# The odd layer's input projection in 21 slabs instead of 22, with four of the first group's slabs on half of the columns

**Profiler page.** The page is one execution under the profiler, slowest core; times in us unless marked ns, Lnnn a source line. Parts: engine busy times, 40 slices in busy tenths (PEclk is TensorE's granted clock), DMA queues, the critical chain, the costliest instruction groups (busy, mean ns, idle before and its releaser), DMA issues.

```text
span 2653.0 us, 40770 instructions
## 1 busy us (share of the span) xinstructions
PE 2498.9 (94%) x15830; PEld 2198.8 (83%) x15830; DVE 1483.4 (56%) x2335; ACT 1209.5 (46%) x1956; POOL 1456.6 (55%) x2070
## 2 busy tenths in 40 slices
PE   8999999999999998999999988799699998999997
PEld 7999887888888788989889864666577787999997
DVE  2333576343575587653467548988854545553345
ACT  3211355343443534454544456575596734333233
POOL 3322677565676954444477878433344455555554
PEclk9999999999999999999999999899899998999998
DMA  3111222223323221222134231455112232222222
GB/s 139 41 41 48 88 87 89 95 94 97 95 68 114 80 82 61 83 67 83 62 98 141 96 96 44 145 178 170 42 56 98 65 105 80 88 81 95 88 87 82
DMA packets 97068, 235.51 MB, mean 89 GB/s; under 512 B 11434, under 2 KB 32458, under 8 KB 96490
## 3 DMA queue, kind: packets, MB, share of 16 engines
q1 hardware_dynamic: 85344, 210.95, 24.7%
q10 hardware_dynamic: 11530, 21.94, 2.3%
HBM read 219.40 MB, written 13.45 MB: 88 GB/s over the span
## 4 chain that ended last, share of the span: by engine, by line
PE 30%; DVE 12%; ACT 3%; POOL 3%; issue 2%; DMA 0%; ACTq 0%; DVEq 0%; POOLq 0%
PE PS L679 9%; PE PS L680 9%; PE PS L683 9%; DVE SC L2215 2%; DVE m8a L2217 2%; POOL WL L1582 1%; DVE cvA L1881 1%; PE PS L959 1%; DVE cvA L1879 1%; PE PS L853 1%; PE PS L944 1%; PE PS L930 1%; POOL SC L1641 0%; DVE ssc L2187 0%; DVE HLA L1999 0%
## 5 line engine op out<-in xcount | busy, mean ns | idle before, releaser
L1582 POOL TENSOR_TENSOR WL<-RAW,WH 128x256 fp32r<-128x256 f32 x1440 | 1147.1, 826 | 1130.3 <-ACT WH L1099 1130.1
L679 PE MATMUL PS<-XH,WH 128*128 128x272 f32 (+2 forms) x3312 | 1059.7, 330 | 29.5 <-DVE XL L1799 10.3
L680 PE MATMUL PS<-XL,WH 128*128 128x272 f32 (+2 forms) x3312 | 1043.0, 325 | 0.0
L683 PE MATMUL PS<-XH,WL 128*128 128x272 f32 (+2 forms) x3312 | 872.8, 326 | 2.2 <-POOL WL L1582 2.2
L679 PEld LDWEIGHTS PS<-XH,WH 128*128 128x128 f32 x3312 | 628.9, 190 | 101.2 <-issue 50.7
L1099 ACT ACTIVATE WH<-RAW 128x1024 fp32r<-128x1024 f32 (+2 forms) x400 | 388.5, 971 | 637.8 <-DMA RAW<-in_slabs 611.7
L680 PEld LDWEIGHTS PS<-XL,WH 128*128 128x128 f32 x3312 | 628.1, 190 | 40.1 <-issue 1.0
L683 PEld LDWEIGHTS PS<-XH,WL 128*128 128x128 f32 x3312 | 558.5, 189 | 44.8 <-POOL WL L1582 2.8
L679 PE MATMUL PS<-HH,WH 128*128 128x272 f32 (+1 forms) x880 | 263.6, 314 | 21.1 <-DVE HL L1999 18.5
L680 PE MATMUL PS<-HL,WH 128*128 128x272 f32 (+1 forms) x880 | 260.9, 311 | 0.0
L683 PE MATMUL PS<-HH,WL 128*128 128x272 f32 (+1 forms) x880 | 216.3, 311 | 0.0
(11 more groups left out here) (335 smaller groups left out, 3130.4 us busy)
## 6 DMA issues: line engine op xcount, KB each, us to landing
RAW<-in_slabs SPq DMA_DIRECT2D x272, 512.0 KB, 3.6
RAW<-in_slabs SPq DMA_DIRECT2D x96, 384.0 KB, 3.0
RAW<-in_slabs SPq DMA_DIRECT2D x32, 256.0 KB, 2.7
KP<-in_ck SPq DMA_DIRECT2D x16, 256.0 KB, 3.4
VP<-in_ck SPq DMA_DIRECT2D x16, 256.0 KB, 3.5
KP<-in_cv SPq DMA_DIRECT2D x16, 256.0 KB, 3.1
VP<-in_cv SPq DMA_DIRECT2D x16, 256.0 KB, 3.2
xb_rows<-spill ACTq DMA_DIRECT2D x8, 272.0 KB, 2.1
```

The source lines that it names most:

```text
L679: pe.matmul(o, WH[n % 3][:, k, :], hi(k)[:, c], start=first, stop=False)
L680: pe.matmul(o, WH[n % 3][:, k, :], lo(k)[:, c], start=False, stop=False)
L683: mm = pe.matmul(o, WL[n % 3][:, k, :], hi(k)[:, c], start=False, stop=last)
L1582: pool.tensor_tensor(WL[n % 3][:, rows, :], RAW[n % 3][:, rows, :], WH[n % 3][:, rows, :].bitcast(F32), ALU.subtract).then_inc(w_lo, 1)
```

**Starting point.**

| | before |
|---|---|
| median of 3 runs | 2656.95 us (2651.55, 2656.95, 2658.07) |
| profiled execution, first to last instruction | span 2653.0 us; its own device time is not listed apart from the three runs |
| TensorE matmul busy | 2498.9 us, 94% |
| weight loads of TensorE busy | 2198.8 us, 83% |
| VectorE, ScalarE, GpSimd busy | 56%, 46%, 55% |
| mean granted clock of TensorE | 0.975 |
| odd projection, GA | about 818 to 936 us of the span |
| odd projection, GB | about 1401 to 1531 us of the span |

**Reference program.**

```python
h = x @ w_in                                     # 1024 -> 2632 columns
q  = partial_rope(h[..., O_Q:O_K].reshape(n, t, N_HEADS, HEAD_DIM), pos)
k  = partial_rope(h[..., O_K:O_V].reshape(n, t, N_HEADS, HEAD_DIM), pos)
v  = h[..., O_V:O_QI].reshape(n, t, N_HEADS, HEAD_DIM)
qi = partial_rope(h[..., O_QI:O_KI].reshape(n, t, IDX_HEADS, IDX_DIM), pos)   # 512 columns
ki = partial_rope(h[..., O_KI:O_WI][:, :, None, :], pos)[:, :, 0]             # 64 columns
wi = h[..., O_WI:ODD_COLS]                                                    # 8 columns
...
dots  = relu(einsum('nthd,nsd->nths', qi, ki_all))
score = einsum('nth,nths->nts', wi, dots)
_, idx = lax.top_k(score, 256)                   # over the positions up to the query's own
```

**Patch.** The head weights (8 rows) and the indexer's key (64 columns, which the old slab held twice) come in one slab, loaded by two transfers of 64 columns each; ScalarE copies the key from the slab's upper 64 rows into both halves of the row buffer, and the head weights from its first 8 rows. In GA the four slabs of the indexer's queries are computed, copied and rotated on columns 256 to 511 only, and alternate with the four slabs of the keys. The steps beside the projection (products of the indexer, turning of the head weights, the rounds of the top-k, loads of pages) keep their places against the slabs' new numbers, except that the head weights of GB are turned at slab 8 of 21, where they were turned at slab 10 of 22.

```diff
-IN1_ORDER = (20, 21, 16, 17, 18, 19, 12, 13, 14, 15, 8, 9, 10, 11, 4, 5, 6, 7, 0, 1, 2, 3)
+SLAB_KI, SLAB_WI = 20, 21
+IN1_ORDER = ((ROWS_KI, 16, 12, 17, 13, 18, 14, 19, 15, *ROWS_Q, *ROWS_V, *ROWS_P),
+             (ROWS_KI, *ROWS_QI, *ROWS_K, *ROWS_Q, *ROWS_V, *ROWS_P))
+RANKED = slice(HALF // 2, HALF)
+HALF_ROWS = [I1A + i for i, s in enumerate(IN1_ORDER[GA]) if s in ROWS_QI]
...
-TOPA = dict(zip(range(I1A + 16, F0C + 26), [2] * 32))
+TOPA = dict(zip(range(I1A + 15, F0C + 26), [2] * 32))
...
-    if I1A + 7 <= n < I1A + 15:
-        return [2 * (n - I1A - 7)]
-    if I1B + 11 <= n < I1B + 15:
-        return [16 + 2 * (n - I1B - 11)]
+    if I1A + 6 <= n < I1A + 14:
+        return [2 * (n - I1A - 6)]
+    if I1B + 10 <= n < I1B + 14:
+        return [16 + 2 * (n - I1B - 10)]
...
         def chunks(n):
...
+            if n in HALF_ROWS:
+                return [(PS[:, 2 * (n % 2), RANKED], RANKED)]
             return spans(GROUP_OF[n], 2 * (n % 2))
...
             def load_slab(n):
...
-                sp.dma_start(RAW[n % 3][:, 0:kc, :], io["slabs"][SLAB_OF[n], :, 0:kc, :]).then_inc(loaded[n % 3], 16)
+                if n in I1:
+                    sp.dma_start(RAW[n % 3][:, :, 0:64], io["slabs"][IN1 + SLAB_WI, :, :, 0:64]).then_inc(loaded[n % 3], 16)
+                    sp.dma_start(RAW[n % 3][:, :, 64:P], io["slabs"][IN1 + SLAB_KI, :, :, 64:P]).then_inc(loaded[n % 3], 16)
+                else:
+                    sp.dma_start(RAW[n % 3][:, 0:kc, :], io["slabs"][SLAB_OF[n], :, 0:kc, :]).then_inc(loaded[n % 3], 16)
...
-                if t == 0:
-                    pe.wait_ge(roped, 7)
+                if t < 8:
+                    pe.wait_ge(roped, 3 + IN1_ORDER[GA].index(ROWS_QI[t // 2]))
...
-                if (i, end) == (5, 0):
+                if (i, end) == (4, 0):
                     weights_turn(GA)
...
-                if (n, end) == (I1B + 10, 0):
+                if (n, end) == (I1B + 8, 0):
                     weights_turn(GB)
...
+            def key_copied(n):
+
+                gr = GROUP_OF[n]
+                if gr == GB:
+                    act.wait_ge(ln_d, KD * 4)
+                act.wait_ge(mm_done, n + 1)
+                keys = slot(n)[64:128]
+                for half in (slice(64, 128), slice(0, 64)):
+                    act.activation(by_bank(row_of(gr, 0)[half, :], gr), keys, ACT.Copy)
+                act.activation(by_bank(wiT[gr][:, :], gr), slot(n, HEADS), ACT.Copy).then_inc(evac_done[n % 2], 1)
...
-            def rotate(gr, i, dst):
+            def rotate(gr, i, dst, cols=slice(None)):
...
-                if (n, end) == (I1B + 10, 1):
+                if (n, end) == (I1B + 8, 1):
                     weights_kept(GB)
```

More of the change, by code:

```diff
@@ L53 @@
 OUT1 = IN1 + 22
+N1 = 21
 UP1 = OUT1 + KD
@@ L71 @@
 I1A = F0B + BLOCK0
-F0C = I1A + 22
+F0C = I1A + N1
 O1A = F0C + FFN_SLABS - BLOCK0
 I1B = O1A + KD
-F1A = I1B + 22
+F1A = I1B + N1
 O1B = F1A + FFN_SLABS
@@ L80 @@
 PASSES = (F0A, F0B, F1A, F1B)
-IN1_ORDER = (20, 21, 16, 17, 18, 19, 12, 13, 14, 15, 8, 9, 10, 11, 4, 5, 6, 7, 0, 1, 2, 3)
-I_QI, I_K, I_Q, I_V, I_P = 2, 6, 10, 14, 18
-IN1_SLABS = [IN1 + s for s in IN1_ORDER]
+ROWS_P, ROWS_V, ROWS_Q, ROWS_K, ROWS_QI, ROWS_KI = range(0, 4), range(4, 8), range(8, 12), range(12, 16), range(16, 20), 20
+SLAB_KI, SLAB_WI = 20, 21
+IN1_ORDER = ((ROWS_KI, 16, 12, 17, 13, 18, 14, 19, 15, *ROWS_Q, *ROWS_V, *ROWS_P),
+             (ROWS_KI, *ROWS_QI, *ROWS_K, *ROWS_Q, *ROWS_V, *ROWS_P))
+I_V, I_P = 13, 17
+IN1_SLABS = [[IN1 + s for s in order] for order in IN1_ORDER]
+RANKED = slice(HALF // 2, HALF)
+HALF_ROWS = [I1A + i for i, s in enumerate(IN1_ORDER[GA]) if s in ROWS_QI]
 FFN0, FFN1 = list(range(UP0, IN1)), list(range(UP1, SLABS))
[L85 to L88, removed]
+SLAB_OF = (list(range(IN0, OUT0)) + 2 * list(range(OUT0, UP0)) + FFN0 + FFN0[:BLOCK0] + IN1_SLABS[GA] + FFN0[BLOCK0:]
+           + list(range(OUT1, UP1)) + IN1_SLABS[GB] + FFN1 + list(range(OUT1, UP1)) + FFN1)
+GROUP_OF = ([None] * 20 + [GA] * KD + [GB] * KD + [GA] * FFN_SLABS + [GB] * BLOCK0 + [GA] * N1 + [GB] * (FFN_SLABS - BLOCK0)
+            + [GA] * KD + [GB] * N1 + [GA] * FFN_SLABS + [GB] * (KD + FFN_SLABS))
 FFN_DEPTH = [kc for nb in BLOCKS for kc in [KD] * (2 * nb) + [nb] * KD]
-DEPTH_OF = ([KD] * F0A + FFN_DEPTH + FFN_DEPTH[:BLOCK0] + [KD] * 22 + FFN_DEPTH[BLOCK0:] + [KD] * (KD + 22) + FFN_DEPTH
+DEPTH_OF = ([KD] * F0A + FFN_DEPTH + FFN_DEPTH[:BLOCK0] + [KD] * N1 + FFN_DEPTH[BLOCK0:] + [KD] * (KD + N1) + FFN_DEPTH
             + [KD] * KD + FFN_DEPTH)
@@ L95 @@
     LOW_PIECES.append(LOW_PIECES[-1] + depth // LOW_PIECE)
+LOADS = []
+for n in range(STEPS):
+    LOADS.append((LOADS[n - 3] if n >= 3 else 0) + (2 if n in I1 else 1))
 assert len(SLAB_OF) == len(GROUP_OF) == len(DEPTH_OF) == STEPS
@@ L162, in dots_at @@
         return []
-    if I1A + 7 <= n < I1A + 15:
-        return [2 * (n - I1A - 7)]
-    if I1B + 11 <= n < I1B + 15:
-        return [16 + 2 * (n - I1B - 11)]
-    if I1B + 19 <= n < F1A + DOTS67:
-        return [24 + 2 * (n - I1B - 19)]
+    if I1A + 6 <= n < I1A + 14:
+        return [2 * (n - I1A - 6)]
+    if I1B + 10 <= n < I1B + 14:
+        return [16 + 2 * (n - I1B - 10)]
+    if I1B + 18 <= n < F1A + DOTS67:
+        return [24 + 2 * (n - I1B - 18)]
     if F1A + DOTS67 <= n < F1A + DOTS67 + 8:
@@ L405, in bias_of, with row_of @@
             return {0: MB01, 1: MB23, 3: MB67}[b // 2][:, at0:at0 + P * (b + 1)]
+        def row_of(gr, i):
+            return qf[gr][(i + 1) % 2]
         def products(t):
@@ L648, in _ @@
                 load_slab(n)
-                if I1B + 16 <= n < I1B + 22:
-                    if n == I1B + 16:
+                if F1A - 6 <= n < F1A:
+                    if n == F1A - 6:
                         sp.wait_ge(pt_in, 16)
@@ L653, in _ @@
                             sp.wait_ge(xb_out[j], 8 * KD)
-                    index_pages(n - I1B - 16)
+                    index_pages(n - F1A + 6)
                 if F1A + 3 <= n < F1A + 5:
@@ L781, in odd @@
             def odd(gr):
-                for i in range(22):
+                for i in range(N1):
                     slab(I1[gr] + i, rows_of(XH, gr), rows_of(XL, gr),
@@ L786, in weights_turn @@
             def weights_turn(gr):
-                n = I1[gr] + 1
-                wait_emptied(pe, n)
+                wait_emptied(pe, I1[gr])
                 f, bank = (24, 4) if gr == GA else (29, 7)
@@ L1097, in split_high @@
                     kc = DEPTH_OF[n]
-                    act.wait_ge(loaded[n % 3], 16 * (n // 3 + 1))
+                    act.wait_ge(loaded[n % 3], 16 * LOADS[n])
                     act.activation(WH[n % 3][:, 0:kc, :], RAW[n % 3][:, 0:kc, :], ACT.Copy).then_inc(w_hi, 1)
@@ L1451, in copied @@
                 act.wait_ge(mm_done, n + 1)
-                act.activation(by_bank(qf[gr][i % 2][:, 0:WID[gr]], gr), slot(n), ACT.Copy, scale=scale).then_inc(evac_done[n % 2], 1)
+                if n in HALF_ROWS:
+                    act.activation(row_of(gr, i)[:, RANKED], slot(n)[:, RANKED], ACT.Copy).then_inc(evac_done[n % 2], 1)
+                else:
+                    act.activation(by_bank(row_of(gr, i)[:, :], gr), slot(n), ACT.Copy, scale=scale).then_inc(evac_done[n % 2], 1)
+            def key_copied(n):
[7 more added lines that the diff above has]
+                act.activation(by_bank(wiT[gr][:, :], gr), slot(n, HEADS), ACT.Copy).then_inc(evac_done[n % 2], 1)
+                if gr == GB:
+                    wait_emptied(act, n)
+                    act.dma_start(wis.rearrange("s h q -> h s q"),
+                                  wiB[:, HALF:WID[GB]].rearrange("p (s q) -> p s q", s=SEQS)).then_inc(wi_out, 16)
             def tables(gr):
@@ L1458, in in1 @@
             def in1(gr):
-                for i in range(22):
+                for i, rows in enumerate(IN1_ORDER[gr]):
                     n = I1[gr] + i
@@ L1463, in in1 @@
                     ahead(n)
[L1464 to L1470, removed]
-                    elif i < I_V:
[L1472 to L1476, removed]
+                    if rows == ROWS_KI:
+                        key_copied(n)
+                    elif i < I_V:
+                        act.wait_ge(roped, 13 * gr + i + 1)
+                        copied(n, i, HD ** -0.5 if rows in ROWS_Q else 1.0)
                     elif i < I_P:
@@ L1479, in in1 @@
                         if v < 2:
-                            act.wait_ge(roped, 13 * gr + i)
+                            act.wait_ge(roped, 13 * gr + i + 1)
                         else:
@@ L2067, in projection @@
                     beside(first + m, 1)
-            def rotate(gr, i, dst):
-                r = 13 * gr + (i - 1 if i else 0)
-                x, shuffled = qf[gr][i % 2][:, :], sh[gr]
+            def rotate(gr, i, dst, cols=slice(None)):
+                r = 13 * gr + i
+                x, shuffled = row_of(gr, i)[:, cols], sh[gr][:, cols]
                 dve.wait_ge(rope_in, 32 * (gr + 1))
```

(19 more changed lines are left out.)

**After the run.** Run time went down by 0.85%.

The kernel after the change took 2634.31 us (median of four runs, 2632.81 to 2640.39) against 2655.69 us for the kernel before (four runs, 2651.55 to 2658.07): 21.4 us less, a ratio of 0.9915 over the runs with a 95% interval of 0.9895 to 0.9935 (the two medians alone give 0.9919). The profiled execution took 2632.81 us, its span is 2631.1 us.

What follows compares the result with a forecast made beforehand. The prediction took TensorE to bound both changed stages. Matmul time removed (22.7 us) plus a shorter wait (4) minus losses (7) gave about 20 us less: 2637 us, range 2627 to 2648.

Steps and rivals of the forecast that it cites:

- the matmul time taken out of two stages: Both groups' projections: one slab less in each and four slabs on half the columns, together 22.7 us less.
- One slab less: Both groups' projections: a slab of 5.56 us in the first and 6.02 us in the second goes, 11.6 us less.
- The four slabs on half of the columns: First group's projection: four slabs on half the columns take half, 2.8 us each, 11.1 us less.
- The two smaller terms: Beside the matmul time: 4 us gained from a shorter wait and 7 us of losses.
- Most of that wait should go: Second group: weights turned two slabs ahead shorten TensorE's 3.46 us wait, perhaps the clock dip too; 3 to 6 us gained.
- The forecast's 3.5 us for what the slow clock cost before: Second group, stretch around the long wait: mean clock 0.90, 3.5 us lost before the change.
- The losses: Costs set against the gains: shared slab's load, ScalarE's table issues and GpSimd, 7 us together.
- the shared slab's load: First group's start: 2,048 packets of 256 bytes, 4 to 6 us on sixteen engines, cause 3 us of idle.
- ScalarE's issues: First group: table issues leave ScalarE's next weight split until 826.92, too late for a slab at 827; 2 us lost.
- 2 for GpSimd: First group's half slabs: low parts need about 3.3 us, alternation gives 4.2 on average; another 2 us may be lost.
- The strongest way to slower: Both stages: small packets cost as much as large, loads over 10 us late, GpSimd stalls; 2662 us. Slower overall: chance 0.02.

**Why the prediction was right.**

The kernel became 21.4 us faster, 20 were forecast. The main cause is the matmul time taken out of two stages that TensorE bounds, 22.5 us; 22.7 were forecast for it. One slab less, by the merge of the indexer's key and the head weights, gives 5.6 us in the first group and 6.0 in the second, as forecast from the pace of the matmuls; with this merge alone, on full columns, the two stages were 5.3 and 8.9 us shorter than before and the kernel took 2641.07 us. The four slabs on half of the columns ran in about 2.85 us each where they had taken 5.57, 10.9 us together; 11.1 were forecast. Of these 10.9 us the first group's stage kept 6.1 against the merge alone (128.8 to 122.6 us), and 10.3 (118.5 us) once ScalarE's DMA issues no longer stood in the way.

The two smaller terms, 4 us of gain from a shorter wait and 7 us of losses, came out near for other reasons than the prediction gave; that they fit is luck.

"Most of that wait should go", of the 3.46 us that TensorE waits for the turned head weights in the second group, failed. The products behind it wait for two things, and the earlier turn moved only the one that came last. After the change they waited 4.51 us, for the last row of the first group's layer norm, which VectorE and GpSimd work off beside the projection. These rows kept their slab numbers when the products came one slab earlier. With the turn put one slab later again, the weights were ready 2.0 us before the products began and the wait was 4.69 us. The second group still gained 3.3 us beyond its slab (9.30 − 6.03). Its idle time fell by 1.5 us (9.65 to 8.13): three waits of 2.2 us together for GpSimd's low parts were gone, but the long wait grew by 1.05; why the low parts no longer came late is not shown. And work ran at half clock for 3.2 us in place of 5.4, worth 1.1 us. The remaining 0.7 us are not traced. So 4 us were forecast there and 3.3 measured. The part with the clock is the least firm: the half clock stood for 3.4 us in place of 6.8, but in three of the four experiments for 6.8 again. The forecast's 3.5 us for what the slow clock cost before was too much as well, since 1.5 of the 6.8 us lay in the wait, where nothing ran: 2.7 us.

The losses were forecast as 3 us for the shared slab's load, 2 for ScalarE's issues and 2 for GpSimd. Measured were 0.3, 3.9 and nothing, and 0.8 us in a place that the forecast did not name:

- The load was over-sized. Its two transfers were issued at 810.89 and 811.58 us, and ScalarE began to split the slab at 815.48, 4.6 us after the first issue, where a whole slab in long runs takes 3.6 on the page before; the first slab lost 0.3 us (5.91 for 5.57). From 810.9 to 815.6 us, 2,101 packets kept the 16 DMA engines busy for 66.9% of the time: 24 ns a packet and 3.1 us on each engine, where the forecast took 29 ns and 4 to 6 us. The Trainium skill, DMA: Bandwidth & Descriptors, section "Why small descriptors are slow (HBM only)", puts the overhead of each packet inside a DMA engine at 27% for a 256-byte descriptor. The trace agrees in so far as the load became about 1 us longer, 28%, but it is no test of that figure, because the 4.6 us also hold the second issue, 0.69 us behind the first.
- ScalarE's issues were rightly found and under-sized, 2 us for 3.9. The prediction had them delay the next weight split; what they delayed was the copies out of the shared slab's bank, which the half slab behind it made urgent 2.7 us earlier. TensorE waited 2.18 us, and half clock for 3.4 us followed it: the next key slab took 7.20 us, against 5.54 with the issues spread over later slabs. With the issues spread, the wait and the half clock were gone and the stage was 4.1 us shorter.
- GpSimd cost nothing that shows. The forecast took 826 ns for each low part from the page's mean and expected alternation with key slabs to be what carries it. With the four half slabs in a row the stage was no longer than in alternation (122.1 against 122.6 us), though in both the wait for the bank had given GpSimd a lead. With ScalarE's issues spread that wait was gone, and TensorE still waited for no low part in alternation; in a row without the wait stays open.

The sum as the runs show it is 22.5 for the columns, 3.3 for the second group's waits, and −5 for the first group's (0.3 for the load, 2.2 and 1.7 for the bank and the clock, 0.8 at a later half slab that reaches the indexer's products early), 20.8 us in the two stages. The remaining 1 us between the two profiled spans lies in other stages, of which some became longer and some shorter by 1 to 3 us; no run ties that to the change.

The strongest way to slower, small packets that cost as much as large ones, did not come near: the load cost 0.3 us.

**What to carry to other kernels.**

Where an engine works without gaps, work taken off it is worth its pace, counted from the starts of instructions; it pays in the stage where it stands, even at under 1% of the kernel. Look then at what the shorter step makes urgent: the copy that frees a buffer, and what stands ahead of it in its engine's program order. And before a wait is counted as gain, ask which other condition the same instruction waits for and when that one is met; the profile names only the last.

**What the runs showed of the hardware that was not expected.**

A slab loaded as two transfers of 256-byte runs, 2,048 packets for 512 KB, landed about 1 us later after its first issue than one in long runs (4.6 against 3.6 us). The DMA queues of the kernel after from 798 to 828 us (queue, packets, MB, share of 16 engines' time; q1 holds the slab loads):

```profile
q1 hardware_dynamic: 3291, 3.71, 43.3%
q10 hardware_dynamic: 2016, 0.93, 11.3%
```

and of the kernel before from 800 to 830 us, without that load:

```profile
q1 hardware_dynamic: 1218, 3.25, 35.0%
```

Issuing cost more here: ScalarE's fourteen issues in a row took from 817.47 to 824.74 us, 0.52 us each, and after a split that was under way it copied and split nothing for 6.25 us.

In the first group, in each of the three kernels with a wait of TensorE of 2.2 to 2.4 us there, behind 30 us of matmuls with no gap of over 0.1 us, the granted clock fell to half (1.2 GHz) about 1 us after the work went on and stood there for 3.4 us, which added 1.7 us; the merge alone and the kernel with the issues spread, which have no such wait, kept 2.4 GHz. In the second group the clock fell during the long wait, 0.2 to 2.5 us before its end. It stood at half for 3.4 us in two kernels (waits of 4.39 and 4.51 us) and for 6.8 in four (3.46, 4.53, 4.69 and 4.76 us); what decides between the two is not shown.
